# A decoder block on eight cores: another order and other load times in the first stage, and its seam work moved

## The diff under test

- The engines PE, ACT and DVE each get their own order of the first stage; two products are split into their two halves (a, b) with transposes between.
- The gain row of the first scaling is loaded as one row of 1,024 values in place of 128 copies of it; PE spreads it over the partitions by a product with ones, and DVE copies it from PSUM.
- On SP, x tiles 4 and 5 are issued after the square of tile 1. The GLU weights of blocks 0 to 3 are issued on POOL behind the powers of tiles 0, 1, 7 and 15 (before: three blocks behind 1, 3 and 5, the fourth behind the band matrices), with a fourth weight buffer.
- The DVE block that makes the ones matrices goes behind the third tile's evacuations (the "o" in the list). The buffer of the gated block u is threefold; taps are loaded a block sooner; ACT issues the x tiles 23 and 24 behind block 2 and not in it.
- In the attention part the statistics of the convolution (three DVE instructions) go behind the first two groups of scores. The first two gate values are made with Exp, Ln and Exp on ACT inside the attention part, not with Sigmoid at the start of p4, and the first merge products on DVE go to the end of p2.

```diff
 
 def evac_on_dve(n):
-    return n % 3 == 2
+    return n % 3 == 2 and n - STEP0[NU] not in (0, 1)
...
         self.gbc1 = A.alloc("gbc1", [128, 1024], F32)
+        self.grow = over(self.nc, "grow", [1, 1024], F32, self.o_wq)
+        self.gone = over(self.nc, "gone", [1, 128], F32, self.o_wq + 4096)
         self.wtap = [A.alloc("wtap%d" % i, [128, NPH * NM * NPH], F32) for i in range(2)]
-        self.uT = [A.alloc("uT%d" % i, [128, NPH, HU + TP], BF16) for i in range(2)]
+        self.uT = [A.alloc("uT%d" % i, [128, NPH, HU + TP], BF16) for i in range(3)]
         self.u8 = [A.alloc("u8_%d" % i, [128, NPH, HU + TP], BF16) for i in range(2)]
         self.wcv = [A.alloc("wcv%d" % i, [128, NPH * NM, 128], BF16) for i in range(2)]
...
         self.wg = [A.alloc("wglu%d" % i, [128, 2, 1024], BF16) for i in range(3)]
+        self.wg += [over(self.nc, "wglu3", [128, 2, 1024], BF16, self.o_wq + 6144)]
+        self.wg_slot = [0, 1, 2, 3, 0, 1, 2, 0]
...
-    def own_order(self):
-
-
-        out = [("t", n) for n in range(6)]
-        n = 6
-        for tt in range(4):
-            for c in (0, 1):
-                out.append(("g", c, tt))
-                for k in range(2):
-                    if n < 17:
-                        out.append(("t", n))
-                        n += 1
-        return out + [("g", 0, -1), ("g", 1, -1)]
+    def own_order(self, engine):
+
+        text = {
+            "PE": "t0 t1 t2 t3 g00 t4 t5 g10 t6 t7 g01 t8 t9 a11 t10 t11 b11 g02 t12 t13 a12 t14 t15 b12 g03 t16 g13 g0h g1h",
+            "ACT": "s0 s1 s2 e0 s3 e2 s4 s5 g00 e4 s6 s7 g10 e6 s8 s9 s10 s11 g01 e8 e10 s12 s13 g11 s14 s15 g02 e12 "
+                   "e14 g12 s16 g03 e16 g13 g0h g1h s17 s18 s19",
+            "DVE": "s0 s1 s2 e1 s3 e3 o s4 s5 g00 e5 s6 s7 g10 e7 s8 s9 s10 s11 g01 e9 e11 s12 s13 g11 s14 s15 g02 e13 "
+                   "e15 g12 s16 g03 g13 g0h g1h s17 s18",
+        }[engine]
+        out = []
+        for word in text.split():
+            if word == "o":
+                out.append(("o",))
+            elif word[0] in "gab":
+                out.append((word[0], int(word[1]), -1 if word[2] == "h" else int(word[2])))
+            else:
+                out.append((word[0], int(word[1:])))
+        return out
 
...
@@ -433,8 +442,12 @@
             e.wait_ge(*tk.at("u", c, -1))
             if c >= 2:
                 e.wait_ge(*tk.at("u8", c - 2))
-            e.dma_start(out=self.u_d[c % 2], in_=self.uT[c % 2][:, :, :]).then_inc(*tk.dma("ud", c % 2, c))
-            for m in between:
+            e.dma_start(out=self.u_d[c % 2], in_=self.uT[c % 3][:, :, :]).then_inc(*tk.dma("ud", c % 2, c))
+            for m in between[:3]:
+                store(m)
+            if 2 <= c < KC - 1:
+                taps(c + 1)
+            for m in between[3:]:
                 store(m)
             e.wait_ge(*tk.at("ud", c))
             if c >= 2:
@@ -444,12 +457,15 @@
                             ).then_inc(*tk.dma("u8", c % 2, c) if g == NPH - 1 else tk.dma("u8", c % 2, c, g))
 
         self.pA_load(e, 0)
-        e.dma_start(out=self.gbc1[:, :], in_=self.gbc_d[:, 3, :]).then_inc(*tk.dma("gbc1", 0))
-        for n in range(1, 6):
+        e.dma_start(out=self.grow[:, :], in_=self.gbc_d[0:1, 3, :]).then_inc(*tk.dma("gbc1", 0))
+        for n in range(1, 4):
             self.pA_load(e, n)
         e.dma_start(out=self.vecT[:, :, :].rearrange("p a b -> p (a b)"), in_=self.vecT_d).then_inc(*tk.dma("vec", 0))
         e.dma_start(out=self.bdw[:, :], in_=self.bdw_d).then_inc(*tk.dma("bdw", 0))
         e.dma_start(out=self.cmask[:, :], in_=self.cmask_d).then_inc(*tk.dma("cm", 0))
+        e.wait_ge(*tk.at("sq", 1))
+        for n in range(4, 6):
+            self.pA_load(e, n)
         for n in range(6, 22):
             self.pA_load(e, n)
             if n == 11:
@@ -457,8 +473,8 @@
                 taps(1)
         spread(0)
         spread(1)
+        taps(2)
         for c in range(2, KC):
-            taps(c)
             spread(c, range(4 * (c - 2), 4 * (c - 1)))
             if c == 5:
...
         def load_wg(c):
-            if c >= 3:
-                e.wait_ge(*tk.at("glu", c - 3, -1))
-            e.dma_start(out=self.wg[c % 3][:, :, :], in_=self.w_glu[c]).then_inc(*tk.dma("wg", c % 3, c))
+            if c >= 4:
+                e.wait_ge(*tk.at("glu", max(k for k in range(c) if self.wg_slot[k] == self.wg_slot[c]), -1))
+            e.dma_start(out=self.wg[self.wg_slot[c]][:, :, :], in_=self.w_glu[c]
+                        ).then_inc(*tk.dma("wg", self.wg_slot[c], c))
 
         def add(c, q):
 
@@ -509,20 +526,22 @@
         e.affine_select(out=self.ident[:, :], in_=self.ident[:, :], pattern=[[-1, 128]], compare_op=ALU.not_equal,
                         fill=1.0, base=0, channel_multiplier=1).then_inc(*tk.inc("ident"))
         e.wait_ge(*tk.at("nhalf"))
-        for n in range(19):
+        for n in range(17):
             power(n)
-            if n in (1, 3, 5):
-                load_wg(n // 2)
+            if n in (0, 1, 7, 15):
+                load_wg((0, 1, 7, 15).index(n))
         e.wait_ge(*tk.at("mask", NPH - 2))
         for q in range(4):
             self.pA_weights(e, 0, q)
-        load_wg(3)
+        power(17)
+        power(18)
         e.wait_ge(*tk.at("us0", 1))
         for c in range(2, KC + 2):
-            if c + 2 < KC:
-                load_wg(c + 2)
+            if 3 <= c < KC - 1:
+                load_wg(c + 1)
             if c in (5, 6):
                 u = c - 5
+                e.wait_ge(*tk.at("glu", 3, -1))
                 e.dma_start(out=self.wq[u][:, :, :], in_=self.w_qkv[weight_row(u)]).then_inc(*tk.dma("wq", u, u))
             for q in range(4):
...
+                if (c, tt) in self.slot_of and self.slot_of[(c, tt)] >= 2:
+                    e.wait_ge(*tk.at("u", *self.slots[self.slot_of[(c, tt)] - 2]))
+                k = 16 if tt < 0 else 4 * tt + 3
+                if c < 2:
+                    e.wait_ge(*tk.at(self.pA_ht(k), k))
+                    e.wait_ge(*tk.at(self.pA_ht(k - 1), k - 1))
+            for which in parts:
                 ins = self.mm(e, self.glu_out(c, tt, which),
-                              [(self.wg[c % 3][:, which, kc * 128:(kc + 1) * 128],
+                              [(self.wg[self.wg_slot[c]][:, which, kc * 128:(kc + 1) * 128],
                                 self.hT_own[:, kc, 128 - HALO if tt < 0 else 128 + tt * 512:128 + (tt + 1) * 512])
                                for kc in range(KC)])
-            ins.then_inc(*tk.inc("glu", c, tt))
+            if 1 in parts:
+                ins.then_inc(*tk.inc("glu", c, tt))
 
         def sums(m):
...
@@ -614,12 +636,20 @@
             if m - 2 >= NPOOL:
                 sums(m - 2)
 
+        e.wait_ge(*tk.at("gone"))
+        e.wait_ge(*tk.at("gbc1"))
+        for half in range(2):
+            ins = e.matmul(self.bank[half][:, :], self.gone[:, :], self.grow[:, half * 512:(half + 1) * 512],
+                           start=True, stop=True)
+        ins.then_inc(*tk.inc("gps"))
         e.wait_ge(*tk.at("identb"))
-        for step in self.own_order():
+        for step in self.own_order("PE"):
             if step[0] == "t":
                 transposes(step[1])
+            elif step[0] == "g":
+                glu(step[1], step[2])
             else:
-                glu(step[1], step[2])
+                glu(step[1], step[2], (0,) if step[0] == "a" else (1,))
         for c in range(2, KC):
             for tt in (0, 1, 2, 3, -1):
                 glu(c, tt)
@@ -685,12 +715,10 @@
         e.wait_ge(*tk.at("one"))
         e.activation(out=self.junk[0][:, 0:1], in_=self.one[:, 0:1], func=AF.Square).then_inc(*tk.inc("table"))
         e.wait_ge(*tk.at("table"))
-        for n in range(4):
-            square(n)
-        for step in self.own_order():
-            if step[0] == "t":
-                if step[1] < 16:
-                    square(step[1] + 4)
+        for step in self.own_order("ACT"):
+            if step[0] == "s":
+                square(step[1])
+            elif step[0] == "e":
                 evac(step[1])
             else:
                 gate(step[1], step[2])
@@ -700,10 +728,13 @@
                 gate(c, tt)
                 n = self.halo_tile(c, tt)
                 if n is not None:
-                    if n + 5 < 32:
+                    if n + 5 < 32 and not (c == 2 and n > 17):
                         self.pA_load(e, n + 5)
                     square(n + 3)
                     evac(n)
+            if c == 2:
+                self.pA_load(e, 23)
+                self.pA_load(e, 24)
             for q in range(4):
                 conv_evac(c - 2, q)
...
             phases = lambda a: a.rearrange("p (i f) -> p f i", f=NPH)
             i0 = 0 if tt < 0 else HU + 512 // NPH * tt
-            dst = self.uT[c % 2][:, :, i0:i0 + w // NPH]
+            dst = self.uT[c % 3][:, :, i0:i0 + w // NPH]
             e.wait_ge(*tk.at("sg", c, tt))
```

(149 more changed lines are left out.)

2 lines of the change are left out of this document (removed).

## The computation

```python
def reference(x, ...):
    h = rms_norm(x, g_pre_mix[l])
    z = h @ w_in[l]
    q, k, v, glu_in, z_ga, z_gc = jnp.split(z, ...)
    y_attn = dilated_attention_mixer(q, k, v, rel_bias_table, w_attn_out[l])
    y_conv = conformer_conv_mixer(glu_in, b_glu[l], w_dw[l], b_dw[l], g_conv_ln[l],
                                  b_conv_ln[l], w_conv_out[l], b_conv_out[l])
    merged = jax.nn.sigmoid(z_ga) * y_attn + jax.nn.sigmoid(z_gc) * y_conv
    x = x + rms_norm(merged @ w_mix_out[l], g_post_mix[l])
    h = rms_norm(x, g_pre_ffn[l])
    x = x + rms_norm(swiglu_ffn(h, w_ffn_in[l], w_ffn_out[l]), g_post_ffn[l])

def conformer_conv_mixer(glu_in, ...):
    u, gate = jnp.split(glu_in + b_glu, 2, axis=-1)
    u = u * jax.nn.sigmoid(gate)
    u = causal depthwise convolution of u over 31 positions + b_dw
    u = jax.nn.silu(layer_norm(u, g_ln, b_ln))
    return u @ w_conv_out + b_conv_out
```

## Baseline

| | us |
|---|---|
| median of 3 runs (lowest, highest) | 1355.22 (1354.52, 1356.34) |
| the profiled execution's own time | 1354.89 |
| its span on the slowest core (core 6) | 1353.3 |
| span of the fastest core | 1344.3 |
| PE busy in that span | 1300.2 (96%) |
| DVE, ACT, POOL busy | 669.2, 536.5, 374.8 |

### Its profile

One profiled execution on the slowest core, in us unless ns is written; L12 is line 12 of the kernel. 1 busy time (PEld: TensorE's weight loads), 2 busy tenths in 40 slices (PEclk: granted clock), 3 DMA queues, 4 the chain that ended last, 5 costly groups with the idle time before them and its releaser, 6 DMA issues.

```text
span 1353.3 us, 24887 instructions; the slowest of 8 cores (1344.3 to 1353.3 us)
## 1 busy us (share of the span) xinstructions
PE 1300.2 (96%) x9112; PEld 716.8 (53%) x9112; DVE 669.2 (49%) x772; ACT 536.5 (40%) x867; POOL 374.8 (28%) x427
## 2 busy tenths in 40 slices
PE   2969999999999999999999999999999999999997
PEld 1535556766766766766444444544444444444443
DVE  4758993266666666678634446832212432122123
ACT  4724533366676577576421123621112321111111
POOL 3737870055165165151000002611101210000000
PEclk9989999999999999999999999999999999999999
DMA  9576732233144133286351105348744113444111
GB/s 237 179 154 190 191 98 70 54 91 76 41 103 94 41 91 82 48 161 196 78 94 16 20 12 140 141 76 152 134 78 76 47 63 65 77 77 79 27 52 62
DMA packets 65558, 127.38 MB, mean 94 GB/s; under 512 B 5648, under 2 KB 40480, under 8 KB 65312
## 3 DMA queue, kind: packets, MB, share of 16 engines
q0 software_dynamic: 21344, 51.91, 23.4%
q1 hardware_dynamic: 42656, 68.65, 15.6%
q10 hardware_dynamic: 1440, 5.24, 1.3%
HBM read 155.06 MB, written 22.63 MB: 131 GB/s over the span
## 4 chain that ended last, share of the span: by engine, by line
PE 91%; DMA 3%; DVE 2%; issue 2%; ACT 1%; SPq 1%; POOL 0%; DVEq 0%; ACTq 0%; POOLq 0%
PE ps L320 69%; PE ps L1719 11%; PE ps L1405 4%; PE ps L1138 3%; DMA xin<-x_own 2%; PE ps L1113 2%; DMA u<-u_d 1%; PE ps L1708 1%; SPq L443 1%; PE ps L557 1%; PE ps L1601 1%; DVE xsp L760 0%; DVE wcv L744 0%; DMA u_d<-uT 0%; DVE uT L779 0%
## 5 line engine op out<-in xcount | busy, mean ns | idle before, releaser
L320 PE MATMUL ps<-h2T,wf 128*128 128x512 bf16 x1408 | 304.2, 379 | 0.0
L320 PEld LDWEIGHTS ps<-h2T,wf 128*128 128x128 bf16 x1408 | 137.6, 98 | 166.3
L320 PE MATMUL ps<-hT_own,wq 128*128 128x512 bf16 x768 | 176.9, 382 | 3.6 <-DVE qT L1265 2.0
L1772 DVE TENSOR_TENSOR aT<-sgf,ps 128x512 bf16<-128x512 f32 x88 | 60.5, 687 | 237.1 <-PE ps L320 237.1
L1736 ACT ACTIVATE sgf<-ps 128x512 f32<-128x512 f32 x88 | 52.5, 597 | 245.0 <-PE ps L320 245.0
L1719 PE MATMUL ps<-wf,aT 128*128 128x512 bf16 x660 | 144.1, 379 | 0.0
L1306 DVE SCALAR_TENSOR_TENSOR tmp<-ps,bias 128x1024 f32<-128x1024 f32 x96 | 113.0, 1219 | 52.5 <-PE ps L1113 51.8
L320 PE MATMUL ps<-hT_own,wglu 128*128 128x512 bf16 (+1 forms) x640 | 119.6, 341 | 3.0 <-DVE uT L779 2.6
L320 PEld LDWEIGHTS ps<-hT_own,wq 128*128 128x128 bf16 x768 | 71.9, 98 | 86.1 <-issue 8.4
L320 PE MATMUL ps<-hT_own,hT_halo 128*128 128x512 bf16 x512 | 116.3, 380 | 0.0
L320 PE MATMUL ps<-wq,hT_own 128*128 128x128 bf16 x1536 | 105.5, 222 | 0.0
(11 more groups left out here) (151 smaller groups left out, 1789.4 us busy)
## 6 DMA issues: line engine op xcount, KB each, us to landing
wf<-w_f POOLq DMA_DIRECT2D x55, 512.0 KB, 6.3
wq<-w_qkv POOLq DMA_DIRECT2D x12, 768.0 KB, 7.9
xin<-x_own SPq DMA_DIRECT2D x16, 512.0 KB, 11.8
x<-x_own SPq DMA_DIRECT2D x16, 512.0 KB, 17.4
y<-x SPq DMA_DIRECT2D x15, 512.0 KB, 2.6
bias<-bias SPq DMA_DIRECT2D x12, 512.0 KB, 6.4
xin<-x_halo ACTq DMA_DIRECT2D x10, 512.0 KB, 5.7
u_d<-uT SPq DMA_DIRECT2D x8, 520.0 KB, 4.8
```

Source lines behind the costliest of these rows:

```text
L320: ins = e.matmul(out, l, r, start=(start and i == 0), stop=(stop and i == len(pairs) - 1))
L1772: e.tensor_tensor(out=self.aT[:, j, qq * 512:(qq + 1) * 512], in0=self.sgf[n % 2][:, :], in1=self.bank[self.p6_pair(n) + 1][:, :], op=ALU. ...
```

## Expected

PE was taken as the bound, busy for 96% of the span, so only its idle time could go. Terms 8.5 + 4 + 3 + 0.5 - 1 = 15 us gave 1340 us, 1331 to 1350 us in 8 of 10 cases.

## Timing with the edit

New time over old: 0.9895, so faster.

The changed kernel takes 1341.71 us (median of 4 runs, 1341.41 to 1341.99); the kernel before, with the run taken beside it, 1355.78 us (1354.52 to 1357.7). The ratio is 0.9895 (95% interval 0.9879 to 0.9910): 14.1 us faster.

The account below looks back on a forecast made before the run.

Parts of the forecast that it names:

- The woven part ends near 58 us and not at 66.6 us: First stage: first four tiles land sooner, first product starts ten or more us sooner, woven part ends sooner; 8.5 us gain.
- Fewer transfers beside the return of u: End of first stage: two x tiles later, one weight block sooner shorten u's 11.1 us landing, clock dips less; 4 us.
- The wait for the first merge product goes: Start of merge: PE's 3.1 us wait goes with the sigmoid table load and DVE work ahead of it; 3 us.
- Statistics behind the scores: Start of attention part: moving the convolution statistics behind the scores gains 0.5 us.
- The row product and copy cost about 1 us: Start of first stage: the new gain row product and copy wait for the first small load; about 1 us lost.
- The way to the slow side: Lists misfit, PE in short pieces, clock low longer, u no sooner, new attention waits; about 1359 us, chance 0.04 slower.

## Afterwards

### Why the prediction was right, and where it was not

The prediction was 1340 us, range 1331 to 1350 us, 15 us of gain. The time was 1341.7 us, 14.1 us of gain. The total is right, but only one term of the sum, the 1 us of cost for the gain row, came out as it was given; the others missed both ways and cancelled, and that was luck.

**The main cause.** Two parts of about equal worth made the kernel faster. Everything behind the first stage (the statistics behind the first scores, the Exp table ahead, the first gate and merge products sooner), put into the kernel before alone, brought 8.5 us. The first stage's changes alone brought 7.6 us, and their core is when the GLU weights of blocks 3 and 4 are loaded (2 MB as float32 in DRAM). Before, POOL issued them at 69.3 and 71.6 us on core 6, the store of block 0 of u was issued at 69.5 us and its reads from 74.0 us. With those loads put back beside the store and the reads, the changed kernel took 1352.0 us, 10.3 us more. With only those loads moved, on top of the part behind the first stage, the ratio to the kernel before was 0.9900 against 0.9895 for the whole change.

**"The woven part ends near 58 us and not at 66.6 us", 8.5 us: this step failed.** The store of u, which follows the woven part, was issued 1.2 us later than before on core 6, and at 73.4 us on core 5, where it had been 69.1 us. The step took the x tile that landed at 32.0 us for the one that opens the first product. It was tile 8, the ninth square on ACT; it held up the second product, at 36.0 us, and the first had begun at 26.2 us on that core. After the change the first product began at 19.2 to 20.5 us (24.8 to 27.2 us before), so 5 to 7 us were won at the start, not "ten or more". The sum also took 227 GB/s as the rate of the loads; after the change 317 GB/s were moved from 20 to 30 us. The end of the woven part hung on neither. The new lists put squares behind gates that wait for PE: on core 5 the square of tile 16 stood behind a gate until 59.1 us, POOL gave its power at 61.3 us, the scaling took 3.24 us and not 1.28 beside the band matrices on POOL, and PE stood 3.2 us for the tile. With the three engines' lists as before, the loads as changed, and the powers of tiles 17 and 18 ahead of the band matrices, the first product began only at 28.0 to 29.1 us, and still the store was issued at 66.6 to 68.6 us (67.4 to 69.5 us before) and the kernel took 1340.2 us (ratio 0.9868). So the sooner loads are worth about 1 us at the end of the woven part, not 8.5.

**Fewer transfers beside the return of u, 4 us: right mechanism, too small.** From the issue of the store to the start of the convolution it was 24.7 us on the slowest core and is 14.5 us, 10 us less; on a core that waited 4.2 us it was 19.6 us. The slowest core had waited 10.2 us, and a slow clock followed: the mean granted clock was 0.56 from 90 to 100 us, and the first 40 products of the convolution took 6.8 us against 4.8 us after. Together that is about 12 us. Less the 3.9 us by which the store is issued later (core 6 before, core 5 after) it leaves 8.3 us; the slowest core gained 8.1 us by the end of the first stage. The prediction named the two x tiles and one weight block. The runs moved two weight blocks, always together; their shares were not run apart, and neither were the x tiles, but with these left as they were the weights alone gave the ratio of 0.9900. Where PE still waited in that run, and in the one with the old lists, POOL had issued block 4's weights 0.1 us or more before the last read of u was issued; in the changed kernel it issues them 1.1 to 1.9 us after, and no core waits.
Of such contention the Trainium skill ("DMA: Bandwidth & Descriptors", section "Issuing engines are not separate DMA queues") says that transfers started by the scalar, sync or gpsimd engine run on the same 16 DMA engines and interleave. The trace agrees: the weights are issued by POOL and the store of u by SP, and with both in flight the way from the store's issue to the first read was up to 11.2 us, against 2.7 to 3.1 us in the changed kernel.

**"The wait for the first merge product goes", 3 us: right for the wait, too much for the time.** The wait was 3.1 us and is 0.6 us, and the stretch of the convolution products of the merge took 2.6 us less (179.3 to 176.7 us, core 6 before and core 5 after). But just ahead of it the same part of the change makes PE wait 0.9 to 1.1 us for an evacuation on ACT, on all eight cores, and on core 5 another 1.1 us went to a weight load. From the last scores to the end of the merge's convolution products the slowest core took 188.1 us and takes 187.8 us; over all cores it was 188.0 to 191.3 us and is 186.8 to 187.8 us. The sigmoid table load has not gone, though; it is 1.28 us long as before and only off the path, since the first gate needs no sigmoid and the first merge product is already running at 640.35 us, ahead of the load at 641.34 us. ACT before, then ACT after and DVE after, at the start of the merge:

```profile
653.12 1.28 ACT L1439 ACT_TABLE_LOAD   x1
654.41 0.63 ACT L1439 ACTIVATE sga<-sga 128x512 f32<-128x512 f32 x1
```

```profile
641.34 1.28 ACT L1496 ACT_TABLE_LOAD   x1
```

```profile
640.35 0.69 DVE L1509 TENSOR_TENSOR ta<-ps,sga 128x512 f32<-128x512 f32 x1 [1.81 <-PE ps L320]
```

The Trainium skill ("ScalarE: Activation LUTs", section "What ACT_TABLE_LOAD costs") gives about 1,283 ns for the load, which agrees with 1.28 us here, and about 1,380 ns of drain besides, which this trace does not show: the gate follows the start of the load after 1.29 us.

**Statistics behind the scores, 0.5 us: mis-sized seven-fold or more.** First to last scores takes 378.2 to 378.3 us, and took 381.8 to 381.9 us on three cores and 383.5 us on five, the slowest among them. The first 3.6 us are two waits of PE: 2.0 us for q, whose evacuation on DVE stood behind the statistics, and 1.7 us for k, whose evacuation stood on ACT behind the table load and the first exponentials. The other 1.6 us are a slow clock: on those five cores the eight products behind the first wait took 2.8 to 3.4 us, on the three others 1.9 us (from 260 to 270 us the granted clock was 0.83 on core 6 and 1.00 on core 0). The share of the statistics and that of the table load ahead were not run apart.

**"The row product and copy cost about 1 us": right.** The first transposes began 0.5 to 1.9 us later on the same core. The 512 KB of copies left the queue for it; what that gave was not run apart.

**The way to the slow side** (lists that no longer fit, PE in short pieces, a slow clock, u back no sooner, new waits in the attention part) came true in part: PE works in shorter pieces, the clock falls to 0.83 from 60 to 70 us on core 5, and the store of u is issued later. But the return of u no longer collides with the weights, so the convolution begins no later than before.

### What to carry to other kernels

Where PE waits for a transfer, look at what the other queues issue between its first and its last byte, and move what is needed late: here two weight loads in that stretch decided up to 10 us. Read a landing time together with the instruction that consumes it before you call it the start of something, and ask whether the end of a stage hangs on its start at all. Small work on an engine behind which the next evacuation stands is dear where the pipeline is just starting, since a slow clock of PE can follow the wait (on five cores of eight here); and where cores differ in one execution, the slowest core's wait is the one that is paid.

### What the runs showed of the hardware

The same wait differed by core in one execution: 2.9 to 10.2 us for the return of u before the change, with the same program and the store issued at 67.4 to 69.5 us on the eight cores.

DVE and POOL slow each other. The scaling of a tile takes 1.28 us; beside the band matrices on POOL it took 3.24 us. DVE and POOL of core 5 after:

```profile
61.50 3.24 DVE L791 SCALAR_TENSOR_TENSOR xsp<-xin,stat,gbc 128x1024 bf16<-128x1024 f32 x1 [1.07 <-POOL stat L500]
```

```profile
61.31 10.29 POOL L775 TENSOR_TENSOR wcv<-wtap,mask 128x1280 bf16<-128x1280 f32 x4
```

The tiny power on POOL takes 0.57 us at 46.19 us, when DVE is idle, and 1.43 us at 51.34 us, beside a scaling on DVE. It takes 0.57 us too at 50.32 us, beside the gate product of DVE, which reads one operand from PSUM where the scaling reads both from SBUF. Why they do is not shown by these runs.
